# Constants, parameter loads and first rows moved from opening blocks into the block of the projections

### Which function is being tuned?

```python
def rms_norm(x, g):
    y = xf * lax.rsqrt(jnp.mean(xf * xf, axis=-1, keepdims=True) + EPS)
    return (y * g).astype(x.dtype)

def layer(x, p, ...):
    h = rms_norm(x, p['norm1_g'])
    z = h @ p['w_in']
    (g_q, g_k, g_v, g_g, g_a, f_q, f_k, f_v, f_f, c_a, c_b, p_u) = jnp.split(z, IN_SPLITS, axis=-1)
    # four mixers: gated linear attention, attention with forget gate over pages, depthwise convolution, pooling
    ...
    x = x + mix @ p['w_out']
    x = x + hier_moe(rms_norm(x, p['norm2_g']), ...)
```

### Which lines change?

The two opening blocks are gone, and their work stands inside the block of `projections`. GpSimd builds `eps` and `ident` first, then issues its loads, then builds the other constants ahead of its weight remainders. ScalarE issues two row tiles, SyncE `g1`, `tapw`, the v weights and two row tiles; the other parameters come behind the third slab's load. Each is awaited where it is first used. ScalarE runs one root on a spare value ahead of its first square; the third square stands behind the casts of the v weights. On VectorE the first tile's transposed rows are scaled and split, and the second tile normalised, ahead of the v weights' remainder. The functions `constants_rest` and `load_params` are cut only where they repeat what the first block held.

```diff
--- before.py
+++ after.py
@@ -70,129 +70,111 @@
-def constants(nc, m):
-
-    with nc.Block() as block:
-
-        @block.gpsimd
-        def _(e):
-            for t, v in ((m.ident, 0.0), (m.ones, 1.0), (m.headmean, 0.0), (m.chmean, 1.0 / W),
-                         (m.causal, 1.0), (m.qmask, 0.0), (m.sampmask, 1.0),
-                         (m.carry, 1.0), (m.pagesel, 1.0), (m.reset, 1.0), (m.tail, -1.0), (m.tile_reset, 1.0),
-                         (m.poolw, 0.0), (m.eps, EPS)):
...
-        @block.scalar
-        def _(e):
-
-            for t in range(4):
-                e.dma_start(m.xt[t], m.x_prompt[0, t * P:(t + 1) * P, :]).then_inc(m.x_in[t], 16)
-                if t == 1:
-                    w_rows = m.w_in[0].rearrange("(p k) n -> p k n", k=KC)
-                    e.dma_start(m.wv[:, :, 0:W], w_rows[:, :, GV:GV + W]).then_inc(m.wv_in, 16)
-                    e.dma_start(m.wv[:, :, W:2 * W], w_rows[:, :, FV:FV + W]).then_inc(m.wv_in, 16)
-
-        @block.sync
-        def _(e):
-            loads = [
-                (m.g1[:], m.norm1_g[0].rearrange("(p k) -> p k", k=KC)),
...
-            for to, of in loads:
-
-                e.dma_start(to, of, allow_slow_non_contiguous=True).then_inc(m.s_param, 16)
-            m.n_params = len(loads)
-            e.wait_ge(m.s_param, 16 * m.n_params)
-
-
-    with nc.Block() as block:
-
-        @block.sync
-        def _(e):
-            for g in range(4):
-                o = HD * (g % 2)
-                e.dma_start(m.poolw[o:o + HD, g // 2, o:o + HD], m.pool_w[0, g]).then_inc(m.s_param, 16)
-            e.wait_ge(m.s_param, 16 * (m.n_params + 4))
-
-        @block.vector
-        def _(e):
-
-            e.tensor_scalar(m.fqg8[:], m.fqg[:], HD ** -0.5, None, ALU.mult)
+def constants_first(e, m, consts):
+
+    e.memset(m.eps[:], EPS)
+    e.memset(m.ident[:], 0.0)
+    e.drain()
+    e.affine_select(out=m.ident[:], in_=m.ident[:], compare_op=ALU.not_equal, fill=1.0, base=0,
+                    pattern=[[-1, P]], channel_multiplier=1)
+    e.drain().then_inc(consts, 1)
+
+
+def constants_rest(e, m, consts):
+
+    for t, v in ((m.ones, 1.0), (m.headmean, 0.0), (m.chmean, 1.0 / W),
+                 (m.causal, 1.0), (m.qmask, 0.0), (m.sampmask, 1.0),
+                 (m.carry, 1.0), (m.pagesel, 1.0), (m.reset, 1.0), (m.tail, -1.0), (m.tile_reset, 1.0),
+                 (m.poolw, 0.0)):
+        e.memset(t[:], v)
...
+    e.tensor_copy(m.count[:], m.count_i[:])
+    e.drain().then_inc(consts, 1)
+
+
+def load_params(e, m, consts):
+
+    loads = [
+        (m.cb[:], m.conv_b[0].rearrange("(c p) -> p c", p=P)),
+        (m.ln_g[:], m.conv_ln_g[0].rearrange("(c p) -> p c", p=P)),
+        (m.ln_b[:], m.conv_ln_b[0].rearrange("(c p) -> p c", p=P)),
+    ]
+    for i in range(2):
+        loads.append((m.fqg[64 * i:64 * i + 64, :], m.fox_q_norm_g[0].rearrange("(p a) -> p a", a=1)))
+        loads.append((m.fkg[64 * i:64 * i + 64, :], m.fox_k_norm_g[0].rearrange("(p a) -> p a", a=1)))
+    loads += [
+        (m.g2[:], m.norm2_g[0].rearrange("(p k) -> p k", k=KC)),
+        (m.gla_g[:], m.gla_norm_g[0].rearrange("(c p) -> p c", p=P)),
+        (m.gla_b[:], m.gla_b_a[0].rearrange("(c p) -> p c", p=P)),
+        (m.pscale[:], m.pool_scale[0].rearrange("(c p) -> p c", p=P)),
+        (m.wa2[:], m.gla_w_a2[0]),
+        (m.fb[FROW:FROW + H, :], m.fox_b_f[0].rearrange("(h a) -> h a", a=1)),
+        (m.wr[:, :, 0:NG], m.router_wg[0].rearrange("(p k) n -> p k n", k=KC)),
+        (m.wr[:, :, NG:NG + NE], m.router_we[0].rearrange("(p k) n -> p k n", k=KC)),
+        (m.rb[:, 0:NG], m.router_bg[0].partition_broadcast(P)),
+        (m.rb[:, NG:NG + NE], m.router_be[0].partition_broadcast(P)),
+        (m.pages[:], m.page_table.rearrange("b g -> (b g)").rearrange("(a n) -> a n", a=1)),
+        (m.pages_col[:], m.page_table.rearrange("b g -> (b g)").rearrange("(n a) -> n a", a=1)),
+    ]
+    for to, of in loads:
+
+        e.dma_start(to, of, allow_slow_non_contiguous=True).then_inc(m.s_param, 16)
+    e.wait_ge(consts, 2)
+    for g in range(4):
+        o = HD * (g % 2)
+        e.dma_start(m.poolw[o:o + HD, g // 2, o:o + HD], m.pool_w[0, g]).then_inc(m.s_param, 16)
+    m.n_params = len(loads) + 4
 
 
 def products(e, out, pairs):
@@ -231,6 +213,7 @@
         hT = sb("hT", [P, KC, TOK])
         hT_lo = over("hT_lo", [P, KC, TOK], hT_at)
         ssq = sb("ssq", [P, 4])
+        warm = sb("warm", [P, 1])
         std = sb("std", [P, 4])
         rstd = sb("rstd", [P, 4])
 
@@ -270,6 +253,7 @@
         l_mean, l_sub, l_scaled, n_norm = sem("ln_mean"), sem("ln_sub"), sem("ln_scaled"), sem("n_norm")
 
         squares, meansq, roots = sem("squares"), sem("meansq"), sem("roots")
+        consts, g1_in, tap_in = sem("consts"), sem("g1_in"), sem("tap_in")
 
         w_rows = m.w_in[0].rearrange("(p k) n -> p k n", k=KC)
         NZ = len(Z_ORDER)
@@ -295,6 +279,12 @@
 
             @block.sync
             def _(e):
+                e.dma_start(m.g1[:], m.norm1_g[0].rearrange("(p k) -> p k", k=KC)).then_inc(g1_in, 16)
+                e.dma_start(m.tapw[:], m.conv_w[0]).then_inc(tap_in, 16)
+                for c, src in ((0, GV), (W, FV)):
+                    e.dma_start(wv[:, :, c:c + W], w_rows[:, :, src:src + W]).then_inc(wv_in, 16)
+                for t in range(2, 4):
+                    e.dma_start(xt[t], m.x_prompt[0, t * P:(t + 1) * P, :]).then_inc(x_in[t], 16)
                 for t in range(4, NT):
                     r = rows_of(t)
                     e.wait_ge(normed, t - 3)
@@ -305,6 +295,8 @@
                     if f >= 3:
                         e.wait_ge(z_done, NCH * (f - 2))
                     e.dma_start(wz[:, f % 3, :, :], w_rows[:, :, c:c + P]).then_inc(wz_in[f % 3], 16)
+                    if f == 2:
+                        load_params(e, m, consts)
                 for t in range(NT):
                     r = rows_of(t)
                     e.wait_ge(v_out, t + 1)
@@ -316,15 +308,18 @@
                 for b in range(DEC_B):
                     e.dma_start(m.conv_sample[0, b, NB1 - DEC_L:NB1, :], ctail[DEC_L * b:DEC_L * b + DEC_L, 1, :]).then_inc(v_stored, 16)
                 e.wait_ge(v_stored, 16 * (NT + 1 + DEC_B))
+                e.wait_ge(m.s_param, 16 * m.n_params)
 
             @block.gpsimd
             def _(e):
+                constants_first(e, m, consts)
                 for g in range(2):
                     e.dma_start(cst[:, g, :], m.state_conv[0, g * (DEC_B // 2):(g + 1) * (DEC_B // 2)].rearrange("b t c -> (b t) c")).then_inc(small_in, 16)
                 e.memset(wsm[:], 0.0)
                 e.drain()
                 e.dma_start(wsm[:, :, 0:RANK], w_rows[:, :, GA:GA + RANK]).then_inc(small_in, 16)
                 e.dma_start(wsm[:, :, FROW:FROW + H], w_rows[:, :, FF:FF + H]).then_inc(small_in, 16)
+                constants_rest(e, m, consts)
 
                 for i, (hi, lo, whole) in enumerate(splits):
                     if i == 1:
@@ -352,11 +347,16 @@
                     e.wait_ge(wz_in[f % 3], 16 * (f // 3 + 1))
                     high(3 + f)
 
-                for t in range(3):
+                for t in range(2):
+                    e.dma_start(xt[t], m.x_prompt[0, t * P:(t + 1) * P, :]).then_inc(x_in[t], 16)
+                e.wait_ge(consts, 1)
+                e.activation(warm[:], m.eps[:], ACT.Sqrt)
+                for t in range(2):
                     square(t)
                 e.wait_ge(wv_in, 32)
                 high(0)
                 high(1)
+                square(2)
                 for t in range(NT):
                     if t + 3 < NT:
                         square(t + 3)
@@ -417,11 +417,9 @@
                     e.tensor_scalar(hn[0:r, t % 2, :], xt[b][0:r, :], rstd[0:r, b:b + 1], None, ALU.mult).then_inc(normed, 1)
 
                 norm(0)
-                hi, lo, whole = splits[1]
-                e.wait_ge(w_hi, 2)
-                e.tensor_tensor(lo, whole, hi.bitcast(F32), ALU.subtract).then_inc(w_lo, 1)
+                e.wait_ge(g1_in, 16)
                 for t in range(NT):
-                    if t + 1 < NT:
+                    if 1 <= t < NT - 1:
                         norm(t + 1)
                     r = rows_of(t)
                     e.wait_ge(turned, t + 1)
@@ -435,6 +433,10 @@
                     to = (slice(None), slice(None), slice(t * P, t * P + r))
                     e.tensor_tensor(hT_lo[to], hT[to], hT_hi[to].bitcast(F32), ALU.subtract).then_inc(ht_ready, 1)
                     if t == 0:
+                        norm(1)
+                        hi, lo, whole = splits[1]
+                        e.wait_ge(w_hi, 2)
+                        e.tensor_tensor(lo, whole, hi.bitcast(F32), ALU.subtract).then_inc(w_lo, 1)
 
                         e.wait_ge(rows_mm, 1)
                         e.tensor_copy(tapT[:], ps_z[:, 0, 0:2 * TAPS].rearrange("p (c k) -> p c k", c=2))
@@ -444,6 +446,8 @@
```

(57 more changed lines are left out.)

### What did one profiled run look like?

The page is one execution under the profiler, slowest core; times in us unless marked ns, Lnnn a source line. Parts: engine busy times, 40 slices in busy tenths (PEclk is TensorE's granted clock), DMA queues, the critical chain, the costliest instruction groups (busy, mean ns, idle before and its releaser), DMA issues. The chain is left out here.

```text
span 1278.1 us, 17736 instructions
## 1 busy us (share of the span) xinstructions
PE 1100.9 (86%) x6099; PEld 885.6 (69%) x6099; DVE 818.4 (64%) x1034; ACT 550.0 (43%) x671; POOL 285.4 (22%) x207
## 2 busy tenths in 40 slices
PE   0699999679819978898887999769999999999995
PEld 0588999669616654555654888557888888888883
DVE  0660199929685455555563433578888888988881
ACT  1321322123272242333344221037778777877772
POOL 3120222200160000000000000001554455444532
PEclk9999999889857667879996999959999999999997
DMA  5210111110110235555526421178999999966642
GB/s 146 88 35 17 50 50 36 48 43 10 31 35 4 60 95 174 167 156 154 162 68 218 185 99 66 58 307 337 374 319 320 390 389 390 314 209 197 191 104 34
DMA packets 96783, 195.85 MB, mean 153 GB/s; under 512 B 18507, under 2 KB 72112, under 8 KB 84412
## 3 DMA queue, kind: packets, MB, share of 16 engines
q1 hardware_dynamic: 86284, 162.81, 36.4%
q0 software_dynamic: 7776, 27.99, 8.5%
q10 hardware_dynamic: 2656, 4.19, 1.0%
HBM read 209.12 MB, written 23.89 MB: 182 GB/s over the span
## 5 line engine op out<-in xcount | busy, mean ns | idle before, releaser
L2176 PE MATMUL ps<-low,hgT_hi 128*128 128x512 f32 x352 | 140.1, 398 | 0.0
L202 PE MATMUL ps<-hT_hi,wz_hi 128*128 128x352 f32 x384 | 126.7, 330 | 0.0
L202 PE MATMUL ps<-hT_hi,wz_lo 128*128 128x352 f32 x384 | 125.0, 326 | 0.0
L202 PE MATMUL ps<-hT_lo,wz_hi 128*128 128x352 f32 x384 | 124.6, 325 | 0.0
L2094 DVE TENSOR_TENSOR low<-wg,wg_hi 128x2048 fp32r<-128x2048 f32 x44 | 100.6, 2287 | 10.0 <-PE ps L2177 9.0
L2113 DVE TENSOR_TENSOR low<-wd,wd_hi 128x2048 fp32r<-128x2048 f32 x44 | 100.1, 2286 | 1.1 <-ACT wd_hi L2027 1.1
L1981 POOL DMA_INDIRECT out_y_rows<-yo,scol x22 | 55.7, 2531 | 199.2 <-ACT yo L2044 170.4
L2104 DVE TENSOR_TENSOR low<-wu,wu_hi 128x2048 fp32r<-128x2048 f32 x44 | 98.7, 2284 | 0.0
L379 ACT COPY Z<-ps 128x352 f32<-128x352 f32 x48 | 21.8, 453 | 169.9 <-PE ps L202 169.9
L459 DVE SCALAR_TENSOR_TENSOR Z<-Z,tapT 128x1023 f32<-128x1023 f32 (+29 forms) x60 | 89.9, 1540 | 2.3
L1553 POOL DMA_DIRECT2D normed_rows<-h x9 | 4.9, 544 | 374.9 <-DVE h L1616 374.9
(11 more groups left out here) (439 smaller groups left out, 2561.2 us busy)
## 6 DMA issues: line engine op xcount, KB each, us to landing
wg<-in_exp_w_gate SPq DMA_DIRECT2D x44, 1024.0 KB
wu<-in_exp_w_up SPq DMA_DIRECT2D x44, 1024.0 KB
wd<-in_exp_w_down SPq DMA_DIRECT2D x44, 1024.0 KB
kpg<-in_cache_k SPq DMA_DIRECT2D x128, 128.0 KB, 2.0
vpg<-in_cache_v SPq DMA_DIRECT2D x128, 128.0 KB, 2.4
wz<-in_w_in SPq DMA_DIRECT2D x16, 512.0 KB, 4.3
out_y_rows<-x SPq DMA_DIRECT2D x9, 512.0 KB, 2.6
x<-in_x_prompt SPq DMA_DIRECT2D x8, 512.0 KB, 12.0
```

The lines of the kernel that those rows point to most:

```text
L202: i = e.matmul(out, a, b, start=(k == n == 0), stop=(k == len(pairs) - 1 and n == 2))
L2176: e.matmul(ps[:, 2 * b + n, :], hgT_hi[:, k, :], low(b, c)[:, k - c * KC // 2, :], start=False, stop=False)
```

### How fast was the old version?

| what | us |
|---|---|
| time, median of 3 runs | 1273.05 (1269.68 to 1273.95) |
| span of the profiled execution | 1278.1 |
| busy in the span: TensorE matmul | 1100.9 (86%) |
| busy in the span: VectorE | 818.4 (64%) |
| busy in the span: ScalarE | 550.0 (43%) |
| busy in the span: GpSimd | 285.4 (22%) |
| last constant of the first block on GpSimd starts | 11.31 |
| issue of the pooling weights in the second block starts | 22.47 |
| transposition of the second row tile on TensorE | 1.94 |

### What did the forecast say?

TensorE's wait for its first product was the bound: weights 13 us, casts 16.8, low half 21.7, transposition 23.6, product put at 24.5, 22.7 earlier. So 1273.05 - 22.7 = 1250.4 us, range 1244 to 1257.

### Did it help?

The edit saved 1.2% of the run time.

| | us |
|---|---|
| before, median of 4 runs | 1272.62 (1269.68 to 1273.95) |
| changed, median of 4 runs | 1256.89 (1255.01 to 1259.35) |
| ratio | 0.9882, interval 0.9861 to 0.9903 |

The change makes the kernel faster by about 15 us, where 22.7 us was forecast. The ratio applied to the 1273.05 us of before gives 1258.0 us, just above the range; the median of the changed kernel itself lies just inside it.

A forecast was written before the change was run, and what follows sets the result against it.

The forecast's parts named there:

- TensorE only waits at the head: Head of the projections: TensorE only waits until its first product, 24.5 us instead of 47.24, making the kernel 22.7 us shorter.
- the weights land at about 13 us: Head of the projections: v weights, issued on another queue at about 2.5 us, land at about 13 us.
- ScalarE's table load: Head, on ScalarE: the 1.28 us table load falls into the wait for the rows.
- VectorE's weight remainder ends at 21.7 us: Head, on VectorE: the low half of the v weights takes 4.92 us after the casts, ending at 21.7 us.
- both casts: Head of the projections: two casts of the v weights, together 3.69 us, done at 16.8 us.
- step 4: Head, on GpSimd: loads, constants, then the other low half in 4.51 us, done at 22.5 us, much the same as VectorE.
- The first row tile was scaled and split: Head of the projections: row tile 0 is scaled, transposed and split while the weights still travel.
- The loads were put at: Head, on GpSimd: state and gate loads last until about 8 us.
- The constants were put at: Head, on GpSimd: constants ahead of the other low half take some 10 us.
- The parameter loads cost nothing: Behind the third weight slab: some 20 us of issuing, ahead of a load that waits for TensorE, costs nothing.
- The clock might take the gain back: Following stages: lower TensorE clock gives back over 23 us, kernel ends at 1277 us; chance of slower 0.02.

### Why the forecast gain was too large

The main cause of the measured outcome is the start of TensorE's first product, 33.13 us after the start of the span instead of 47.24; it came no earlier because GpSimd, held up by its drains behind its own DMAs, finished its half of the weight remainder only at 31.46 us. (A drain stands in a program where nothing behind it may start before what is ahead of it is done.) Everything behind the first product kept its length: six kernels with six different starts end about the same time after it. (The starts are from one profiled run each, the medians from 4 runs or more.)

| kernel | first product, us | median, us | difference |
|---|---|---|---|
| before (8 runs) | 47.24 | 1271.06 | 1223.8 |
| changed, with VectorE's old order | 34.65 | 1260.14 | 1225.5 |
| changed | 33.13 | 1256.89 | 1223.8 |
| constants behind the remainder, VectorE's old order | 28.13 | 1250.36 | 1222.2 |
| constants behind the remainder | 25.07 | 1246.73 | 1221.7 |
| small loads on SyncE | 23.42 | 1246.42 | 1223.0 |

The starts spread over 23.8 us, the differences over 3.8.

Step by step, as the prediction took them:

1. *TensorE only waits at the head, and the end follows its first product one to one.* Right within the 3.8 us of the table.
2. *The opening blocks' barriers go, and the weights land at about 13 us whichever queue issues them.* Right within 1.3 us: the first cast started at 14.25 us, the landing took 10.7 us against 10.6 before. ScalarE's table load moved from 26.73 to 1.73 us.
3. *VectorE's weight remainder ends at 21.7 us.* It ended at 20.27. It took 2.29 us, not 4.92, because GpSimd was not running its own remainder beside it. That the forecast came out near was in part luck: both casts were done 1.15 us later than forecast (17.95 against 16.8 us), and the shorter remainder, a consequence of the miss in step 4, more than made up for it. The first row tile was scaled and split by 13.25 us, while the weights still travelled, as forecast.
4. *GpSimd reaches and finishes the other remainder at 22.5 us, "much the same" as VectorE.* This step failed. It ended at 31.46 us, 9.0 us later, and as TensorE needs both halves, that is the whole miss: the first product came at 33.13 us, forecast 24.5. (The terms of the forecast add up to 23.6 us; the 0.9 us above that had no term.) Two terms were too small. The loads were put at "until about 8 us" and lasted to 12.1, as the drain between them left GpSimd idle for 6.21 us. The constants were put at 10 us and took 14.9: the next drain left it idle for 3.23 us, and two selections took 1.67 and 0.67 us where the same took 0.29 and 0.20 in the kernel before. The sum had taken the constants at their length from the kernel before, where no DMA of GpSimd stood ahead of them and VectorE was idle beside them, and the loads at their length from a time with little other traffic, where the convolution loads landed in 2.6 us; in the changed kernel they took 6.2. Against the kernel before, the two drains thus account for some 7 of the 9.0 us and the two slowed selections for 1.9.
5. *The parameter loads cost nothing where they now stand.* Right: from the first product to the first channel mean both kernels take 212 us, and in the changed kernel TensorE was busy in 26.9 of 26.9 us from the first product to 60 us.
6. *The clock might take the gain back.* It did not. The stage in which it moved, the attention over the pages, had 0.83 in the profile of before, 0.87 in that of the changed kernel and 0.89 with the small loads on SyncE, that is in the kernel with the earliest start. Over whole runs it was 0.913 to 0.920 before and 0.916 to 0.921 in the changed kernel. (The 1277 us forecast for this case stand 26.6 us above 1250.4, while "over 23" were named beside them.)

That GpSimd's order is the cause was shown by taking it away in two ways. With the remaining constants put behind the remainder, the first product started at 25.07 us and the kernel took 1246.73 us. With the constants left ahead, but the four small loads issued on SyncE, both gaps vanished, the constants ended at 12.2 us, the first product started at 23.42 us and the kernel took 1246.42 us. Against the 1271.06 us of before that is 24.3 and 24.6 us less; 22.7 us were forecast, for a start at 24.5 us. In both, TensorE waited for VectorE's remainder, as GpSimd's was done before it. So constants alone were not too much, nor loads alone; it was mainly a drain after each pair of loads, standing in front of work that TensorE needed.

Two parts of the change can be priced. VectorE's new order, undone in the changed kernel, moved the first product by 1.5 us, of which 0.4 came from weights that arrived later in that run, and the times did not tell the two apart (0.9910, interval 0.9878 to 0.9943, against 0.9882, interval 0.9861 to 0.9903). With the constants behind the remainder the same order was worth 3.1 us (1250.36 against 1246.73 us). The rest of the 14.1 us is put down to the end of the two blocks and the waits in them; no run took these away alone, so it is a remainder, not a measurement.

### What carries over to other kernels?

When work from an opening block moves into the block that follows, add up each engine's queue again, not only the one that bounded it before: the start was here set by an engine that had finished at 11.5 us and then sat idle. Take no length from the old place: loads, drains and shared operands cost what their new neighbours make of them. Put what is needed first at the head of the queue, or let another engine issue the DMAs of an engine that drains.

### What did the runs show of the hardware?

- A drain on GpSimd waited for DMAs that GpSimd had issued. Behind the convolution loads it left 2.22 us idle in the kernel before (landing in 2.6 us) and 6.21 us in the changed one (6.2 us), behind the gate loads 3.23 us; with the same loads issued on SyncE the first drain left 0.15 us and the second some 0.1. Without a drain between, GpSimd began its remainder at 16.72 us while gate loads of its own landed only by 17.7 us. Whether the drain waits for the landing or for another step of these DMAs was not told apart.
- VectorE and GpSimd shut each other out while both subtract two operands in SBUF. VectorE's remainder took 4.92 us beside GpSimd's, and ended 2.1 us after it (16.72 + 4.53 = 21.25 and 18.47 + 4.92 = 23.39 us with the constants behind the remainder); alone it took 2.29 us. GpSimd's, which had started first, took 4.53 us beside it and 4.50 alone. The other way round, a selection of 0.29 us took 1.67 while VectorE's remainder ran to its end, 20.27 us. This is what the Trainium skill has in "SBUF — State Buffer", section "Who interferes with whom": a VectorE instruction with two SBUF inputs contends with a GpSimd instruction that reads SBUF, the port pair they share is an exclusive lock, and the order of issue decides which of them is blocked. The traces agree. By the same section VectorE's `tensor_scalar` can run in a 2-port mode and then contends with GpSimd too; the scaling of the second row tile took 1.79 us beside GpSimd's memsets, and 0.75 us with the constants behind the remainder, where no memset ran.
- TensorE's granted clock in the attention over the pages varied over six profiles of the same stage, 0.83 to 0.89, and its length with it from 259.7 to 250.7 us. These 9 us are more than the width of the interval of the comparison, about 5 us, so spans of single profiles are not to be subtracted without looking at it.
